# Early loads of constants issued behind more of the first weight slots

### What is the reference?

```
def hybrid_mixer(h, w_in, vg, vb, ws, bs, cw, w_out):
    p = h @ w_in                                     # 1024 x 2176
    a = real(fft over tokens and head dim of p[:, :256])        # as products with DFT tables
    u, v = halves of gelu(p[:, 256:1024])
    v = layernorm(v, vg, vb)                         # v norm rows
    z = einsum('hpq,bcqhd->bcphd', ws, v) + bs       # spatial matrices, columns
    g = u * z
    b_gate, c_gate, xc = thirds of p[:, 1024:]
    y = b_gate * depthwise_conv(c_gate * xc, cw)     # convolution columns
    return concat([a, g, y]) @ w_out

for i in range(2):
    h = h + hybrid_mixer(rmsnorm(h, norm_mix_g[i]), ...)
    hn = rmsnorm(h, norm_ffn_g[i])
    h = h + (swiglu(hn, dense weights) if i == 0 else top-2-of-8 expert swiglu(hn))
return rmsnorm(h, norm_final_g)
```

### What was edited?

In the first layer the spatial matrices are issued ahead of slot 3 instead of slot 2, the DFT tables ahead of slot 5 instead of slot 3, and the v norm rows ahead of slot 6 instead of slot 4. GpSimd issues the columns and the norm and router weights behind them after three used slots instead of one. `MIX_IN_TOKEN` is 4.

```diff
             def small_loads(i):
 
-                if i == 2:
+                if i == 3:
                     sp.dma_start(ws_raw, w_spatial.rearrange("l h p q -> p (l h) q")).then_inc(ws_loaded, 16)
-                if i == 3:
+                if i == MIX_IN_TOKEN + 1:
                     sp.dma_start(cs[:, :, :], dft_seq.rearrange("(t p) n -> p t n", p=P)).then_inc(dft_loaded, 16)
                     sp.dma_start(bd[:, :, :], dft_head.rearrange("c p n -> p c n")).then_inc(dft_loaded, 16)
-                if i == MIX_IN_TOKEN:
+                if i == MIX_IN_TOKEN + 2:
                     for layer in range(DEPTH):
                         sp.dma_start(vg_bc[:, layer, :], vnorm_g[layer:layer + 1, :].to_broadcast([P, W_B])) \
                             .then_inc(row_loaded, 16)
@@
                     j, kh = i // 2, i % 2
                     load(b + i, four_k, w[:, 4 * kh:4 * kh + 4, j * BANK:(j + 1) * BANK])
-                if layer == 0:
-                    small_loads(MIX_IN_TOKEN)
                 for i in range(MIX_IN_FEAT):
+                    if layer == 0:
+                        small_loads(MIX_IN_TOKEN + i)
                     c0 = TOKEN_COLS + 2 * P * i
@@
             pool.memset(tab[:, :, :], 0.0).then_inc(masks_ready, 1)
-            pool.wait_ge(slots_used, 1)
+            pool.wait_ge(slots_used, 3)
             for layer in range(DEPTH):
                 pool.dma_start(bs[:, layer, :], b_spatial[layer]).then_inc(column_loaded, 16)
```

### What does the profiler show before the change?

One profiled execution on the slowest core, in us unless ns is written; L12 is line 12 of the kernel. 1 busy time (PEld: TensorE's weight loads), 2 busy tenths in 40 slices (PEclk: granted clock), 3 DMA queues, 4 the chain that ended last, 5 costly groups with the idle time before them and its releaser, 6 DMA issues.

```text
span 1400.5 us, 18962 instructions
## 1 busy us (share of the span) xinstructions
PE 1377.7 (98%) x7056; PEld 1163.7 (83%) x7056; DVE 1093.9 (78%) x813; ACT 899.8 (64%) x685; POOL 10.4 (1%) x27
## 2 busy tenths in 40 slices
PE   8899999999999999999999999999999999999996
PEld 7889999979888888888888888888888888888885
DVE  4675444465788888888888988888898888888886
ACT  4444443353567777777777777777777777776774
POOL 2000000000000000000000000000000000000000
PEclk9999999999999999999999999999999999999998
DMA  9746555542989999998999999899989989998940
GB/s 320 256 151 199 187 189 190 181 150 77 378 301 365 371 342 345 369 371 321 363 373 343 345 367 363 318 371 374 359 316 364 372 317 371 374 369 309 374 181 32
DMA packets 195702, 420.68 MB, mean 300 GB/s; under 512 B 6848, under 2 KB 41920, under 8 KB 195664
## 3 DMA queue, kind: packets, MB, share of 16 engines
q1 hardware_dynamic: 194800, 418.01, 83.3%
q0 software_dynamic: 864, 2.15, 0.5%
HBM read 419.09 MB, written 1.05 MB: 300 GB/s over the span
## 4 chain that ended last, share of the span: by engine, by line
PE 95%; DMA 1%; SPq 1%; DVE 1%; issue 1%; ACT 0%; DVEq 0%
PE pU L979 9%; PE pU L978 9%; PE pU L977 9%; PE pG L977 9%; PE pG L979 9%; PE pG L978 9%; PE pY L977 8%; PE pY L979 8%; PE pY L978 8%; PE pS L977 3%; PE pS L978 3%; PE pS L979 3%; PE pS L1231 2%; DMA raw<-in_w_in_dram 1%; PE pS L1185 1%; PE pU L1185 1%
## 5 line engine op out<-in xcount | busy, mean ns | idle before, releaser
L638 DVE TENSOR_TENSOR w_lo<-raw,w_hi 128x2048 fp32r<-128x2048 f32 x201 | 458.1, 2289 | 159.3 <-ACT w_hi L430 159.3
L430 ACT ACTIVATE w_hi<-raw 128x2048 fp32r<-128x2048 f32 x201 | 384.5, 1914 | 154.2 <-PE pY L979 58.4
L638 DVE TENSOR_TENSOR w_lo<-late,w_hi 128x2048 fp32r<-128x2048 f32 x144 | 328.1, 2286 | 38.4 <-ACT w_hi L430 38.4
L430 ACT ACTIVATE w_hi<-late 128x2048 fp32r<-128x2048 f32 x144 | 276.0, 1917 | 76.4 <-PE pY L979 44.6
L977 PE MATMUL pY<-w_hi,hT_hi 128*128 128x512 f32 x448 | 177.8, 397 | 1.5 <-issue 1.5
L977 PE MATMUL pG<-w_hi,xT_hi 128*128 128x512 f32 x448 | 179.1, 400 | 0.0
L979 PE MATMUL pY<-w_hi,hT_lo 128*128 128x512 f32 x448 | 177.2, 395 | 0.0
L978 PE MATMUL pY<-w_lo,hT_hi 128*128 128x512 f32 x448 | 177.0, 395 | 0.0
L979 PE MATMUL pG<-w_hi,xT_lo 128*128 128x512 f32 x448 | 175.0, 391 | 0.0
L979 PE MATMUL pU<-w_hi,xT_lo 128*128 128x512 f32 x448 | 174.7, 390 | 0.0
L978 PE MATMUL pG<-w_lo,xT_hi 128*128 128x512 f32 x448 | 174.4, 389 | 0.0
(11 more groups left out here) (238 smaller groups left out, 1917.3 us busy)
## 6 DMA issues: line engine op xcount, KB each, us to landing
late<-in_moe_w_gate_dram SPq DMA_DIRECT2D x56, 1024.0 KB, 6.0
raw<-in_moe_w_up_dram SPq DMA_DIRECT2D x56, 1024.0 KB, 6.4
raw<-in_moe_w_gate_dram SPq DMA_DIRECT2D x48, 1024.0 KB, 6.4
late<-in_moe_w_down_dram SPq DMA_DIRECT2D x48, 1024.0 KB, 5.7
late<-in_moe_w_up_dram SPq DMA_DIRECT2D x40, 1024.0 KB, 7.2
raw<-in_moe_w_down_dram SPq DMA_DIRECT2D x40, 1024.0 KB, 6.9
late_mix<-in_moe_w_down_dram SPq DMA_DIRECT2D x24, 1024.0 KB, 6.4
raw<-in_w_in_dram SPq DMA_DIRECT2D x16, 1024.0 KB, 7.0
```

Of the source, the lines that this page charges most:

```text
L430: act.activation(slot_hi(n), slot_raw(n), ACT.Copy).then_inc(hi_ready, 1)
L638: dve.tensor_tensor(slot_lo(n), slot_raw(n), slot_hi(n).bitcast(F32), ALU.subtract).then_inc(lo_ready, 1)
```

### How long did it take before?

| | before |
|---|---|
| time, median of 3 runs | 1402.27 us (1399.46 to 1402.32) |
| profiled execution, its span | 1400.5 us |
| TensorE busy | 1377.7 us (98%) |
| VectorE busy | 1093.9 us (78%) |
| ScalarE busy | 899.8 us (64%) |
| bytes moved | 420.68 MB, mean 300 GB/s |
| share of TensorE in the chain that ended last | 95% |

### What was expected?

TensorE was taken as bound by the fifth weight slot's arrival in the first input projection: 4.08 us idle plus 1.6 us clock, 5.7 us, cut to 5.3 us for a new wait, giving 1397.0 us (1393.5 to 1401 in 8 of 10).

### What happened to the run time?

New time over old: 0.9976, so close to no change.

| | before | after |
|---|---|---|
| time, median of 11 runs | 1401.17 us (1398.98 to 1402.32) | 1396.55 us (1396.33 to 1398.58) |
| profiled execution, its span | 1400.5 us | 1394.7 us |
| TensorE busy | 1377.7 us (98%) | 1375.9 us (99%) |
| slot 4 (fifth slot): its conversion starts | 34.44 us | 24.40 us |
| slot 6 (seventh slot): its conversion starts | about 40.6 us | 36.59 us |

The ratio of after to before is 0.9976, with a 95% interval of 0.9969 to 0.9984.

What follows compares the result with a forecast made beforehand.

Steps and rivals of the forecast that it cites:

- The idle time in front of slot 4: First layer's input projection: TensorE idle 4.08 us between 36 and 41 us, waiting for the fifth slot; all of it goes.
- The clock's term: In the 7 us behind that idle time the granted clock is 0.77; if it then does not fall, 1.6 us more go.
- The step that failed: Behind 41 us TensorE is busy without a gap in the stages read, so the 5.7 us gain should carry on.
- The credit for the moves: Fifth slot lands 4 us or more earlier: 4.0 us for 1.375 MB of tables and rows, GpSimd's over 0.5 MB on top.
- The columns' new wait: First layer norm, near 41 us, asks for columns issued some 10 us later; strongest way to the other side: 1405 us.
- The spatial matrices: Moved behind the third slot but turned only after it has been multiplied, so they should still be in time.

### Why was the prediction right in the time and wrong in a step?

The main cause of the measured outcome: GpSimd's loads of norm weights, router weights and columns (1.05 MB) no longer run ahead of slot 6, the seventh weight slot of the first layer. Behind that slot stand the layer norm, the conversion of slot 7 and the copies that the second Fourier product (line 1086) waits for. With that one wait moved alone (GpSimd starts after three used slots instead of one) the kernel took 1397.18 us, against 1396.55 us for the whole change, and its slowest run was faster than the fastest run of before; with SyncE's three moves alone it took 1399.63 us, against 1399.29 us of before beside it (ratio 0.9998, 0.9989 to 1.0008). With the norm and router weights alone issued behind four used slots it took 1397.86 us, behind three, where they still ran beside slot 6, 1399.10 us.

- **The time.** Forecast were 1397.0 us and faster by over 0.2%; measured were 1396.55 us and a ratio of 0.9976, faster by 0.24%, with an interval of 0.16% to 0.31%. That the time came within 0.5 us is in part luck. The forecast was taken off a median of before (1402.27 us, three runs) that lay in the upper of its two groups of times, and it priced only a wait at slot 4; the gain against the lower group came from slot 6, because GpSimd's wait was moved as well.
- **The idle time in front of slot 4**, the fifth weight slot. The prediction took 4.08 us of idle time and 1.6 us of a lower clock behind it from the profile of before, 5.7 us in all. Between the two profiles that sum is right: the span fell by 1400.5 - 1394.7 = 5.8 us, the first Fourier product of the layer came at 42.24 instead of 48.09 us, and that of the second layer at 321.66 instead of 327.50, 5.8 us earlier in both. The clock's term was seen by itself in one trace: with the idle time filled by extra products the clock stayed at 1.00 and the stretch to the second Fourier product took 15.0 instead of 16.5 us. Such a fall does not follow on every wait: behind 2.78 us of idle time at the same place, with the columns alone issued late, the clock stayed at 1.00.
- **But that idle time was the property of one execution.** A second trace of the kernel before (span 1397.9 us) has no idle time in front of slot 4, and 51 of 84 executions of before took about as long as that one, near 1399.2 us; whether all of them lack the idle time was not traced. Against those the change gains 1399.2 - 1396.5 = 2.7 us by the medians, not 5.7.
- **The step that failed** is "behind 41 us TensorE is busy without a gap in the stages that I read, so the gain should carry to the end". The profile of before had no second gap only because the first had let slot 6 catch up. In the second trace of before, slot 6 landed at 40.6 us, and through the layer norms, the conversion of slot 7 and the copies of the first Fourier product the second one could not start before 54.38 us. So removing the wait at slot 4 alone is worth 57.11 - 54.38 = 2.7 us where it exists and nothing where it doesn't. The other 54.38 - 51.26 = 3.1 us are what slot 6 sets, and the sum did not have it: with SyncE's moves alone, slot 4's wait gone and the clock at 1.00 up to there, TensorE waited 2.87 us at the second Fourier product. In the second trace of before that wait is only 0.8 us, since the clock stood at 0.50 from 12 to 18 us and had made TensorE 2.1 us late. So the gain is smaller in an execution with such an early fall. Four of the 11 runs of after (1397.45 to 1398.58 us, mean clock 0.995 or 0.996 against 0.998 in the others) look like that, but none of them was traced. From the second Fourier product to the end every trace but one takes 1343.4 or 1343.5 us.
- **The credit for the moves was given to the wrong queue.** The prediction gave 4.0 us to the 1.375 MB of DFT tables and v norm rows, and took GpSimd's transfers as something on top (over 0.5 MB; they are 1.05 MB). With SyncE's three moves alone slot 4 did come 9.9 us earlier, 6.8 us against the second trace of before, more than the 4.0 us worked out for those bytes: it was converted from 24.52 us, before GpSimd issued the norm weights at 24.81 us. But the tables and rows remain ahead of slot 6, which landed at 40.54 us, and TensorE waited 2.87 us there instead. Only GpSimd's norm and router weights, issued from 35.71 us, went behind slot 6 (conversion from 36.59 us). The Trainium skill, "DMA: Bandwidth & Descriptors", section "Issuing engines are not separate DMA queues", says that transfers run on the same 16 DMA engines and interleave, whichever engine issued them. This case agrees: with the norm and router weights behind three used slots, loads issued by GpSimd from 30.05 us had landed by 39.1 us, while the slot 6 that SyncE had issued at 22.49 us landed at 40.48 us.
- **The columns' new wait.** Forecast was that the columns would be issued some 10 us later and be wanted near 41 us. They were issued 10.8 us later, at 30.00 us, and the layer norm started at 40.92 us, 0.1 us after the conversion ahead of it: they cost no wait.
- **The spatial matrices** were in time, as forecast: they were turned from 29.5 us, as before.

What stays open: why slot 4 lands at 31.3 us in one execution of before and at 34.4 us in another, from the same issues, was not found, nor was why the clock falls early in some executions.

### What carries over to other kernels?

When a wait is taken away, look for the next transfer that stands behind the same bytes: moving a load past one slot helps only until the first slot that it is still ahead of. Count all loads that run at the time, from every issuing engine, not only those of the queue in which the slot stands, and time the deferred ones so that they run after the last urgent slot has landed and not merely later. Before a gap of a few microseconds is taken from a profile, a second trace of the same kernel should show it too.

### What did the runs show of the hardware that was not expected?

- While 15 KB of columns (2 loads of 3 KB and 6 of 1.5 KB) were being fetched and no norm weights ran, the core moved 285 GB/s (23 to 29 us) or 266 GB/s (35 to 41 us) instead of 357 GB/s, at a higher busy share of the DMA engines (1.12 and 1.15 against 1.09).
- A fall of the granted clock appeared at different places in executions of the same kernel: 0.77 on average behind 4.1 us of idle time (41 to 48 us) in one trace of before, 0.50 from 12 to 18 us in the other. Behind the 2.87 us of idle time with SyncE's three moves alone it was 0.69 from 54 to 57 us and 0.74 from 57 to 60 us, and the rest of the program took 1.6 us more. Behind 2.78 us of idle time with the columns alone issued late it stayed at 1.00.
